# Expert weights loaded in another order, in a two-layer trunk with a mixture of experts

### What is the reference?

```python
def hierarchical_moe(h, w_rg, b_rg, w_re, b_re, w_gate, w_up, w_down):
    """Top-1 expert group, then top-2 SwiGLU experts inside that group."""
    ...
    for grp in range(MOE_GROUPS):
        hid = (jax.nn.silu(jnp.einsum('td,edf->tef', t, w_gate[grp]))
               * jnp.einsum('td,edf->tef', t, w_up[grp]))
        out = out + jnp.einsum('tef,efd->td', hid * gate[:, grp, :, None].astype(hid.dtype), w_down[grp])
    return out.reshape(b, s, d).astype(h.dtype)

def reference(...):
    for layer in range(DEPTH):
        h = rms_norm(x, mix_norm[layer])
        mix = ...            # even_layer_mixer or odd_layer_mixer, each ending in "@ w_out"
        x = x + mix.astype(x.dtype)
        h = rms_norm(x, moe_norm[layer])
        x = x + hierarchical_moe(h, ...)
    return x
```

### Which lines change?

Three things are changed in the order of SyncE's loads, and with them where the last two units of each out-projection stand. Per quad q from 4 on, one expert's gate and up weights are issued, then the four down weights of quad q-1, then the other three experts; before, the down weights of quad q-1 came ahead of all four experts. Units 10 and 11 of each out-projection take the places of units 6 and 7 (`LATE`) instead of those of units 4 and 5, whose places come free for experts sooner; the loads into `XG` and `XD` are put in the order in which places come free. In layer 1 the two experts of `extra_in` go ahead of out-projection unit 8 instead of behind it. The bytes are the same.

```diff
--- before.py
+++ after.py
@@ -377,6 +377,24 @@
                         for i in range(len(plan))]
 
 
+        LATE = 4
+
+        def out_no(u):
+
+            for l in (0, 1):
+                n = u - unit_no[slot_of[l, "out", OUT_UNITS[l][0][0]], OUT_UNITS[l][0][1]]
+                if 0 <= n < 12:
+                    return n
+            return None
+
+        def user_before(u):
+            n = out_no(u)
+            return u - LATE if n is not None and n >= UNITS + LATE else u - UNITS
+
+        def unit_place(u):
+            n = out_no(u)
+            return (u if n is None or n < UNITS + LATE else u - LATE) % UNITS
+
         UNIT_SLOT = (1, 2)
         UNIT_RING = 4
 
@@ -539,10 +557,10 @@
                     for m in range(2):
                         load("gu_in", 2, j, m)
 
-                def gate_up_in(q):
+                def gate_up_in(q, part=slice(0, 4)):
 
                     sp.wait_ge(sem("gu"), gate_ups(l, q - 2))
-                    for e in range(4 * q + GU_RING - 8, min(4 * q + GU_RING - 4, G * E)):
+                    for e in range(4 * q + GU_RING - 8, min(4 * q + GU_RING - 4, G * E))[part]:
                         for m in range(2):
                             load("gu_in", e // 4, e % 4, m)
 
@@ -578,8 +596,8 @@
 
                 def unit_free(r):
 
-                    last = units_through[l] - UNITS
-                    sp.wait_ge(sem("unit_used"), last + (r - last) % UNITS + 1)
+                    last = units_through[l]
+                    sp.wait_ge(sem("unit_used"), max(u for u in range(last - 12, last) if unit_place(u) == r) + 1)
 
                 def into_units(j):
                     unit_free((1, 3, 5, 1)[j])
@@ -601,17 +619,17 @@
                     extra_in(0)
                     for n in range(8, 12):
                         unit_in(l, n)
-                    down_into_units(0)
-                    down_into_units(1)
-                    into_units(1)
+                    into_units(0)
+                    into_units(3)
+                    into_units(2)
+                    down_into_units(2)
+                    down_into_units(3)
                     ring_free(9, 0)
                     ring_free(10, 1)
                     ring_free(11, 2)
-                    down_into_units(2)
-                    down_into_units(3)
-                    into_units(2)
-                    into_units(0)
-                    into_units(3)
+                    into_units(1)
+                    down_into_units(0)
+                    down_into_units(1)
                 else:
                     chunk_free(7, 3)
                     chunk_free(8, 0)
@@ -620,30 +638,32 @@
                     into_slot(1, "c_R", 2)
                     unit_in(l, 6)
                     unit_in(l, 7)
-                    unit_in(l, 8)
                     sp.wait_ge(sem("c_O"), 4)
                     extra_in(2)
                     extra_in(0)
-                    for n in range(9, 12):
+                    for n in range(8, 12):
                         unit_in(l, n)
+                    into_units(2)
+                    down_into_units(2)
+                    down_into_units(3)
                     ring_free(9, 0)
                     ring_free(10, 1)
                     ring_free(11, 2)
+                    into_units(1)
+                    down_into_units(0)
+                    down_into_units(1)
                     into_units(0)
                     into_units(3)
-                    down_into_units(0)
-                    down_into_units(1)
-                    into_units(1)
-                    down_into_units(2)
-                    down_into_units(3)
-                    into_units(2)
                 sp.wait_ge(sem("m_lg"), l + 1)
                 extra_in(1)
                 spill_in(l)
-                for q in range(2, QUADS):
-                    gate_up_in(q)
-                    if q < QUADS - 1:
-                        down_in(q)
+                gate_up_in(2)
+                down_in(2)
+                gate_up_in(3)
+                for q in range(4, QUADS):
+                    gate_up_in(q, slice(0, 1))
+                    down_in(q - 1)
+                    gate_up_in(q, slice(1, 4))
                 last_down_in()
 
             def spill_in(l):
@@ -679,7 +699,7 @@
         def unit_views(i, j):
 
             layer, what, c = plan[i]
-            s, u = slot_at(i), unit_no[i, j] % UNITS
+            s, u = slot_at(i), unit_place(unit_no[i, j])
             w = (CHUNKS[layer] if what == "in" else OUT_CHUNKS)[c][2]
             if in_ring(i):
                 o = 768 * (ring_no(i, j) % UNIT_RING)
@@ -697,7 +717,7 @@
             if plan[i][0] and i == slot_of[1, "in", 0]:
                 act.wait_ge(sem("dn"), downs(0, ORDER[-1]))
             if u >= UNITS:
-                act.wait_ge(sem("unit_used"), u - UNITS + 1)
+                act.wait_ge(sem("unit_used"), user_before(u) + 1)
             raw, hi, _ = unit_views(i, j)
             gain = row_gain(i, j)
             done(nc.scalar.activation(hi, raw, ACT.Copy, scale=1.0 if gain is None else gain), "unit_hi")
@@ -747,8 +767,8 @@
                 order = sorted(range(4), key=lambda jj: unit_no[i, jj])
                 first, final = 2 * order[0], 2 * order[3] + 1
                 pe.wait_ge(sem("unit_lo"), u + 1)
-                wh = WH[:, u % UNITS, 0:2 * w].rearrange("p (k n) -> p k n", k=2)
-                wl = WL[:, u % UNITS, 0:2 * w].rearrange("p (k n) -> p k n", k=2)
+                wh = WH[:, unit_place(u), 0:2 * w].rearrange("p (k n) -> p k n", k=2)
+                wl = WL[:, unit_place(u), 0:2 * w].rearrange("p (k n) -> p k n", k=2)
                 for kk in range(2):
                     k = 2 * j + kk
                     for n in range(n_out):
```

### What did one profiled run look like?

The page is one execution under the profiler, slowest core; times in us unless marked ns, Lnnn a source line. Parts: engine busy times, 40 slices in busy tenths (PEclk is TensorE's granted clock), DMA queues, the critical chain, the costliest instruction groups (busy, mean ns, idle before and its releaser), DMA issues.

```text
span 557.7 us, 11361 instructions
## 1 busy us (share of the span) xinstructions
PE 508.3 (91%) x4780; PEld 424.1 (76%) x4780; DVE 284.8 (51%) x538; ACT 246.8 (44%) x481; POOL 82.5 (15%) x101
## 2 busy tenths in 40 slices
PE   5999999998899988699999999999988889998866
PEld 5999999996664655349999999799987666465533
DVE  2669988756312120047899536687656631212103
ACT  5667578664342323045645734322527434232402
POOL 5814831100000000012000750001110000000000
PEclk9999999999999999799999999899999999999979
DMA  9992243789799999979454333000348989999992
GB/s 317 298 353 84 63 164 134 286 305 410 280 407 408 409 408 409 358 267 324 158 197 156 113 114 114 1 4 2 123 158 282 410 327 411 408 409 409 408 354 76
DMA packets 58292, 143.88 MB, mean 258 GB/s; under 512 B 4884, under 2 KB 31728, under 8 KB 58112
## 3 DMA queue, kind: packets, MB, share of 16 engines
q1 hardware_dynamic: 57088, 141.68, 68.1%
q0 software_dynamic: 976, 1.38, 1.1%
q10 hardware_dynamic: 176, 0.07, 0.1%
HBM read 142.07 MB, written 1.05 MB: 257 GB/s over the span
## 4 chain that ended last, share of the span: by engine, by line
PE 73%; DVE 12%; ACT 6%; issue 5%; DMA 2%; SPq 0%; POOL 0%; ACTq 0%; DVEq 0%
PE PS L2309 11%; PE PS L726 6%; PE PS L728 6%; PE PS L727 6%; PE PS L2268 5%; PE PS L2365 4%; PE PS L762 3%; PE PS L764 3%; PE PS L763 3%; PE PS L2397 3%; PE PS L2398 2%; DVE SL L1459 2%; PE PS L2492 2%; DVE WL L722 2%; PE PS L2288 1%
## 5 line engine op out<-in xcount | busy, mean ns | idle before, releaser
L726 PE MATMUL PS<-WH,HTH 128*128 128x384 f32 (+2 forms) x272 | 90.7, 333 | 4.0 <-DVE WL L722 2.0
L722 DVE TENSOR_TENSOR WL<-RAW,WH 128x768 fp32r<-128x768 f32 (+2 forms) x84 | 77.2, 952 | 25.8 <-ACT WH L703 25.5
L728 PE MATMUL PS<-WH,HTL 128*128 128x384 f32 (+2 forms) x272 | 87.6, 322 | 0.0
L727 PE MATMUL PS<-WL,HTH 128*128 128x384 f32 (+2 forms) x272 | 87.5, 322 | 0.0
L1459 DVE SCALAR_TENSOR_TENSOR HID<-SIL,MW,PS 128x128 f32<-128x128 f32 x18 | 6.3, 347 | 127.7 <-ACT SIL L1124 127.7
L703 ACT ACTIVATE WH<-RAW 128x768 fp32r<-128x768 f32 (+2 forms) x84 | 63.3, 797 | 7.2 <-DMA RAW<-od_w_out 3.6
L726 PEld LDWEIGHTS PS<-WH,HTH 128*128 128x128 f32 x272 | 51.3, 189 | 5.6 <-issue 2.8
L727 PEld LDWEIGHTS PS<-WL,HTH 128*128 128x128 f32 x272 | 51.4, 189 | 0.0
L728 PEld LDWEIGHTS PS<-WH,HTL 128*128 128x128 f32 x272 | 51.3, 188 | 0.0
L2309 PE MATMUL PS<-XG,GT 128*32 128x256 f32 x384 | 40.6, 406 | 10.7 <-issue 10.7
L1124 ACT ACTIVATE SIL<-PS,MW 128x128 f32<-128x128 f32 x18 | 6.6, 368 | 95.0 <-PE PS L2309 84.5
(11 more groups left out here) (381 smaller groups left out, 1091.9 us busy)
## 6 DMA issues: line engine op xcount, KB each, us to landing
RAW<-moe_w_down SPq DMA_DIRECT2D x32, 512.0 KB, 12.1
RAW<-od_w_in SPq DMA_DIRECT2D x9, 1536.0 KB, 6.6
RAW<-moe_w_gate SPq DMA_DIRECT2D x24, 512.0 KB, 6.9
RAW<-moe_w_up SPq DMA_DIRECT2D x24, 512.0 KB, 8.0
XD<-moe_w_down SPq DMA_DIRECT2D x24, 512.0 KB, 9.9
XG<-moe_w_gate SPq DMA_DIRECT2D x24, 512.0 KB, 12.8
XG<-moe_w_up SPq DMA_DIRECT2D x24, 512.0 KB, 13.8
RAW<-ev_w_in SPq DMA_DIRECT2D x5, 1536.0 KB, 13.5
```

What stands on the lines that cost most here:

```text
L722: done(nc.vector.tensor_tensor(out=lo, in0=raw, in1=hi.bitcast(F32), op=ALU.subtract), "unit_lo")
L726: nc.tensor.matmul(ps, ah, bh, start=start, stop=False)
L727: nc.tensor.matmul(ps, ah, bl, start=False, stop=False)
L728: return nc.tensor.matmul(ps, al, bh, start=False, stop=stop)
```

### How fast was the old version?

| | before |
|---|---|
| median of 3 | 560.6 us (558.1 to 561.18) |
| the profiled execution: its time | 559.74 us |
| its span | 557.7 us |
| mean granted TensorE clock | 0.978 of full |
| TensorE busy | 508.3 us, 91% |
| VectorE busy | 284.8 us, 51% |
| ScalarE busy | 246.8 us, 44% |
| moved by DMA | 143.88 MB, mean 258 GB/s |

### What did the forecast say?

The expert stage was taken as bound by gapless transfers at 410 GB/s. From 560.6 us, 10 us for both layers' expert stages and 0.7 us for layer 1's out-projection were subtracted, giving 549.9 us, range 546.5 to 554.5.

### What happened to the run time?

Faster: a run takes 2.6% less time than it did.

| | before | after |
|---|---|---|
| median | 560.63 us | 545.67 us |
| range of the runs | 558.1 to 561.18 | 544.99 to 545.97, and one at 556.53 |
| ratio of the two, 95% interval | | 0.9737 (0.9706 to 0.9769) |
| span of the profiled execution | 557.7 us | 543.5 us |
| mean granted TensorE clock | 0.978 | 0.987 |

One run of after, 556.53 us at a clock of 0.966, is disturbed; it is left out of the ratio, but not of the median. The change makes the kernel 15.0 us faster; 10.7 was forecast, with a range that ended at 546.5 us.

A forecast was written before the change was run, and what follows sets the result against it.

The forecast's parts named there:

- the rest of the sum: Beyond the 10 us from both layers' expert stages, the forecast counted only 0.7 us, from layer 1's out-projection.
- the first term: Layer 1's out-projection: 0.7 us of TensorE's 1.64 us wait counted as won back.
- Landing of the last expert: Last quad, each layer: the last gate and up product starts about 5.1 us sooner, at 226.9 and 533.6 us.
- The experts' stage: Expert stage of both layers: 5.0 us less a layer, 10 in all.
- The half us given back per layer: End of each layer's experts: the last down weights land late, giving back up to 0.5 us of 5.4 and 5.6.
- The smaller waits of the earlier quads add nothing: Quads before the last: their waits are the same backlog and add nothing to the gain.
- Experts loaded sooner ahead of the routing gain nothing by being there sooner: Loads put ahead of the router: no gain, since the buffers were already full when the first quad freed them.
- The out-projection of layer 1: Two experts no longer stand before the last out-projection weights: 0.7 us of TensorE's 1.64 us wait won back.
- The strongest case to the contrary: Added in-order waits empty the queue 1 to 2 us at five quads a layer: about 565 us; chance of slower 0.03.

### Why was the prediction right in its mechanism and missed the time?

The forecast was 549.9 us, range 546.5 to 554.5; the kernel took 545.67, against 560.63 before. The main cause of the gain is the order at the last quad of each layer. Before, expert 31's gate and up weights stood in the queue behind the four down weights of quad 6, 2.1 MB that TensorE needs later. With only that one swap made, the kernel took 548.2 us against 559.05 (ratio 0.977), as much as with the whole new order in the quads (547.9, ratio 0.978).

The step that failed is the rest of the sum. The wait in layer 1's out-projection was counted as 0.7 us won back and measured 1.6, and the sum had no term for half clock and for the first load, which made 2.6 us of the 14.2 between the two profiled executions; 10.0 + 1.6 + 2.6 is 14.2. With the first term put right alone, the forecast would have been 549.0 us, inside its range and still over the measured time.

- **Landing of the last expert: right.** The forecast had the last gate and up product start 5.1 us sooner, the time of 2.1 MB at 410 GB/s. Counted from the first such product of its layer it started after 82.1 us instead of 87.3 (layer 0) and 81.7 instead of 87.0 (layer 1). The Trainium skill ("DMA: Bandwidth & Descriptors", section "Queues, rings and completion order") says that each DMA engine consumes the descriptors of a ring in their order; by that rule what stands ahead is what delays, and the trace agrees, with 5.2 and 5.3 us for 2.1 MB.
- **The experts' stage: right in size, in part by luck.** 5.0 us were forecast for each layer; the stages shrank from 97.4 and 97.3 to 93.0 and 91.7 us, 4.4 and 5.6, together 10.0.
- **The half us given back per layer: wrong, and made good by the clock.** The forecast had the last quad's down weights come 0.5 us late. From quad 6's down product to the last quad's it took 4.7 us before and 4.7 after, so nothing was given back. In layer 0, though, the last gate and up product ran almost wholly at half clock (6.39 us, in full clock 3.66) and held up the down product behind it. Two misses of opposite sign nearly cancelled, which is luck.
- **The smaller waits of the earlier quads add nothing: right, as far as it can be seen.** With the swap at the last quad alone they were still there (0.77 and 2.19 us), and the time was the same as without them, to within some 2 us. They were the same backlog, met earlier.
- **Experts loaded sooner ahead of the routing gain nothing by being there sooner: right.** With all of that moved and the old order in the quads the two 5.4 us waits were back, and the gain was 2.7 us, none of it in the expert stages (98.5 and 97.0 us).
- **The out-projection of layer 1: mis-sized.** 0.7 us of TensorE's 1.64 us wait was counted back, without a reason for the number. All of it came back: from layer 0's last down product to the router it took 184.9 us before, 183.3 with the change and 183.1 with the reordering ahead of the routing alone, with about the same half clock in each. With only the four loads of two experts put ahead of the out-projection's unit 8, the kernel took 557.4 us against 559.05 (ratio 0.9954, 0.8 to 4.2 us less). The forecast looked at TensorE's wait and not at the order on VectorE, where the residual add that it waited for stood behind the split of the late unit. That a trace has no such wait is not enough by itself: with the swap at the last quad alone, which leaves these loads as they were, TensorE did not wait there either, as half clock from 406 to 411 us had made it late itself, while VectorE still idled 1.27 us for the late unit.
- **The rest was not in the sum at all: the first load and time at half clock.** In the traces 2.6 us of the 14.2 lie ahead of layer 0's experts and in layer 1's routing. 0.9 of it is the first load, for which TensorE waited 5.2 instead of 6.1 us; its transfer took 3.98 to 4.91 us in the eight traces, and the profiled execution of before had the longest. Most of the rest is half clock in the two routing stages, which the profiled run before had and that of after had not. Windows of before, then of after (length, busy time of PE, PEld, DVE, ACT and POOL, granted clock, DMA share, GB/s):

```profile
138.00:139.00 1.00, 1.00 (x3) 0.30 (x2) 0.93 (x4) 0.26 (x2) 0.00 (x0) 0.50 1.02 406
445.00:446.00 1.00, 1.00 (x3) 0.41 (x3) 0.93 (x4) 0.21 (x2) 0.00 (x0) 0.50 1.04 418
```

```profile
137.00:138.00 1.00, 0.39 (x3) 0.24 (x3) 0.93 (x4) 0.32 (x2) 0.00 (x0) 1.00 1.02 406
437.00:438.00 1.00, 0.44 (x2) 0.15 (x2) 0.93 (x4) 0.46 (x2) 0.00 (x0) 1.00 1.01 401
```

The 0.50 is the lower of the two levels, 1.2 GHz. Such stretches come and go by the run. Six of the kernels, the one before among them, are the same program up to layer 0's experts: three traces had half clock in that routing from 136 or 137 us on, two from 130 on, and one not at all. The experts began at 144.3 to 144.9 us in the first five and at 143.0 in the last, the time that after had, so the 1.7 us that after has less up to there also come without the change. The Trainium skill ("TensorE: Matmul & The Clock Gate", section "Part 1: The HAM clock gate (the "warmup" mystery)") says that the number of slow products at the start of a kernel varies from run to run of the same kernel; the traces show the like further on, with the places just named.

How much of the miss in the timed runs this is can be estimated, not shown. Over 19 runs of the kernel before, a line fitted through time and mean clock falls by 2.7 us for each 0.01 of clock. Those 19 had 559.05 us in the median and a mean clock of 0.975; the runs of after between 545.0 and 546.0 us, taken at another time, have a middle of 545.4 and a mean clock of 0.987. 0.012 of clock are 3.2 us by that line, which leaves 10.4 us of the 13.7, near the 10.7 forecast. The line is loose: 13 later runs of the kernel before give 3.8 us for each 0.01 without one run at a clock of 0.927, and 0.8 with it. A kernel with both reorderings but without the new places of the units points the same way, more steeply: 545.0 and 545.8 us at clocks of 0.990 and 0.987, 550.7 and 552.0 at 0.977, some 5 us for each 0.01. What stays open is how much of the higher clock is owed to the change, whose last-quad waits are shorter, and how much to the few runs: the four kernels with the old quad order had means of 0.975 to 0.983, the four with the new one 0.983 to 0.987. That a higher clock by itself does not bring the time down was seen where TensorE was kept busy through the old wait with filler products: clock 0.983, both last products back at 3.66 us, yet 2.5 us slower, with a new stop of 3.59 us elsewhere and an end 1.6 us longer.

The strongest case to the contrary, that waits added to the issuing queue would leave it empty, did not come about: the share of the DMA engines stayed at 1.02 to 1.03 from 156 to 228 us.

### What carries over to other kernels?

Where a stage is bound by one queue of transfers, put the loads in the order in which they are used, down to the last block: 2.1 MB in front of the one expert that TensorE waited for cost about 5 us a layer, while for the same disorder at the earlier blocks no cost was seen in the end (it would have shown from some 2 us on). And count a wait back in full where its only cause is taken away: the 1.64 us ahead of the router came back whole, where 0.7 us had been forecast. When a wait is traced to a late transfer, follow the in-order engine between them: what waits behind the late item moves with it. And where the clock moves between two levels, give a forecast's range the width that the runs before show; here 19 of them lay between 557.3 and 564.4 us.

### What was not expected of the hardware?

- A wait of 3.55 us and one of 2.79 us for weights were each met by half clock: the product behind them took 6.39 and 5.03 us instead of 3.66. So even a shortened wait can cost clock, and the shorter wait had not always the shorter slow stretch: after 5.38 and 5.36 us of idling the same product took 5.58 and 5.84. Nor did every such wait cost it: in two other kernels with the new order in the quads the product came after 2.82 and 2.88 us of waiting and ran at full clock, in 3.66 us. The Trainium skill ("TensorE: Matmul & The Clock Gate", section "HAM oscillation — how this bites in real kernels") describes a kernel whose waits for DMA throttle the next tile each time; the traces agree for the four waits named first, and not for those of 2.82 and 2.88 us. The last of these, then the wait of 2.79 us in after, as TensorE's timeline has them:

```profile
227.87 0.41 PE L2311 MATMUL PS<-XG,GT 128*32 128x256 f32 x2 [2.88 <-issue]
...
524.82 0.64 PE L2329 MATMUL PS<-XG,GT 128*32 128x256 f32 x2 [2.79 <-issue]
```

- Filler products in the wait kept the full clock (3.66 us in both layers), and yet the kernel became slower, with a stop of 3.59 us at another place that no release explains and an end 1.6 us longer. That the fillers brought these about is not shown; what is shown is that they did not pay here (2.5 us more over ten runs), although TensorE had nothing else to do.
